# Attention of an encoder block: neighbourhood heads two slots ahead of global heads, three score tiles moved into the in-projection

## The chip, the cores and the metric

The kernel runs on one core of a Trainium2 chip. The metric is the device time of one execution in microseconds (us). Engines are named as in the profile: PE (TensorE matmul), PEld (its weight loads), DVE (VectorE), ACT (ScalarE), POOL (GpSimd) and SP (SyncE, which here only issues DMAs; SPq is its queue).

## The reference

One encoder layer, applied with the same weights to two sequences of 512 tokens and 1024 features. The 16 heads of 64 features fall into two groups that see the same normalised input:

```python
proj = rms_norm(x, norm_attn_g) @ w_in
ya = global_gqa_attention(rope(rms(qa)), rope(rms(ka)), va)      # group A: 8 heads, 2 key heads, all 512 keys
yb = neighbourhood_attention(qb, kb, vb, nat_rel_bias, rows)     # group B: 8 heads, 8 rows x 16 columns window
y = concatenate([rms_norm(ya, out_norm_a_g), rms_norm(yb, out_norm_b_g)], -1)
x = x + y @ w_out
x = x + square(relu(rms_norm(x, norm_mlp_g) @ w_up)) @ w_down
return rms_norm(x, final_norm_g)
```

Group B adds a learned relative bias to its scores before the softmax. All of it is in float32. The kernel reorders tokens by grid column, so that the window of 128 queries lies within 256 consecutive keys.

## The kernel before

The program is one block with an instruction list for each engine; semaphores join them. The order of the work is written out by hand: every engine runs its own copy of the same loop, and what it does in a pass follows from the pass number and fixed lags. A float32 product is made of three float32r products (high x high, high x low, low x high), so each weight piece is split by ACT into its high part and by DVE into its low part.

**In-projection.** Seven blocks (numbers 0 to 6) of 8 steps each. In step k PE multiplies weight piece k (`run_block`, L1172) into four or eight of the eight PSUM banks. Block 5 makes the B values of the second sequence in banks 4 to 7, block 6 those of the first in banks 0 to 3; after each, ACT moves the even banks and DVE the odd ones to `pj` (`take`). In block 6 PE also turns, after step 2, the first query pair and the keys of group A (`early_turns`); ACT and DVE split these in their steps 4 to 6 (`prep_high`, `prep_low`). They have nothing more to split for w_in after step 3.

**Attention.** A list of 75 slots, `for s in range(NSLOT)`. A tile is 128 queries of one head; there are 64 A tiles and 64 B tiles. In slot s, before the change, the stages of the two groups are these:

- Group A: `score_max(s)` on PE (L1263) gives 128x512 scores, DVE takes their row maxima (`row_max`, L2237) in the next slot and, after four tiles, writes the shifts of the head (`row_shift`, L2249). `score_turned(s-6)` on PE (L1279, L1280) makes the transposed scores with the shift in them, ACT takes the exponential (`exp_a`), `values_a(s-10)` (L1321) multiplies with the values.
- Group B: `score_b(s)` on PE (L1294) makes 128x256 scores in PSUM bank 7, from a stack of high and low parts of q and k (tile `stk`). It waits until `bias_max(s-1)` on DVE (L2264) has read the bank; `bias_max` adds the bias and takes the maximum. `exp_b(s-1)` on ACT (L1768), `turn_b(s-2)` on PE (L1306), `copy_turned(s-2)` on ACT, and `values_b(s-3)` on PE (L1343). Tiles with q = 1 or 2 read their values from `vsh`, a copy of the B values that is shifted by 64 partitions.

`b_at(s, lag)` gives the B tile that a stage with this lag handles in slot s.

The order within a PE slot is `score_turned`, `score_b`, `score_max`, `turn_b`, `values_a`, `values_b`, then the turn of a new query pair, if one is due (slots 4, 8, 16 and so on).

**Operands of group B.** POOL makes the high and low parts of two heads at a time in one staging tile (`stage(pair)`, L2427 to L2430). SP copies them to the stack of each head, four DMAs for one head (`load_stack(head)`, L758 and L759), into three rotating buffers. `stage(pair)` waits until both stacks of the pair before it have landed. SP works through its list in order:

```python
load_stack(0)            # after PE's block 5
copy_k(0); copy_q(0); copy_q(1)
sp.wait_ge(lo_split, PIECE_OUT)
load_stack(1)
sp.wait_ge(w_used, PIECE_OUT)      # PE has ended block 6
sp.wait_ge(act_evac, ACT0)         # and its four banks are in pj
sp.wait_ge(dve_evac, DVE0)
load_vsh(0, 0, A_VW, vsh_landed[0])
load_vsh(0, A_VW, TMW - TVB, vsh_rest)
for s in range(NBS):
    if s % TPB == 0 and s // TPB + 2 < NB * BH:
        load_stack(s // TPB + 2)
```

So the first two DMAs behind the wait (L783, L784) bring the `vsh` of heads 0 and 1, two more the rest, and the next four bring the stack of head 2, whose first tile is B tile 8. The s of this list on SP is only an order; SP doesn't know the slots of PE.

After the slots come the out-projection, and the MLP, which takes 700 of the 1120 us.

Of the kernel before, what the change touches and what calls it, by code (L numbers as in the profile page):

```python
# [22 lines left out]
ALU = mybir.AluOpType  # L23
ACT = mybir.ActivationFunctionType
# [7 lines left out]
NT = TOK // P  # L32
TPB = NT // NB
DT = D // P
# [23 lines left out]
KW = 256  # L58
# [3 lines left out]
B_VARIANT = [0, 1, 1, 2]  # L62
# [10 lines left out]
NA, NBS = NB * AH * TPB, NB * BH * TPB  # L73
A_ORDER = [0, 4, 1, 5, 2, 6, 3, 7]
A_HEADS = [(b, h) for b in range(NB) for h in A_ORDER]
B_HEADS = [(b, h) for b in range(NB) for h in range(BH)]
# [10 lines left out]
A_BANKS, OB_BANK, PT_BANK, PREP_BANK, OA_BANK, B_BANK = (0, 1, 2), 3, 4, 5, 6, 7  # L87
SB_SLOTS, PROB_SLOTS, PTA_SLOTS, PTB_SLOTS = 3, 3, 2 * TPB, 2
BIG = 3.0e38
# [9 lines left out]
X_SQUARES = {(0, 4): [0, 1], (0, 5): [2, 3], (1, 3): [4], (1, 4): [5], (1, 5): [6, 7]}  # L99
X_ROOTS = [(0, 5), (1, 5)]  # L100
EARLY_TURN, EARLY_HIGH, EARLY_LOW = 2, 4, 5
PREP_NO = {p: n for n, (_, p) in enumerate(PREPS)}


# [22 lines left out]


def b_at(s, lag=0):
    return s - lag if 0 <= s - lag < NBS else None  # L130


A_EVENTS = []
# [37 lines left out]
N_PJ, N_OUT = 7, 4  # L171
# [148 lines left out]
def encoder_program(nc, xs_in, xTs_in, w_in, bias_tab, w_gains, norm_mlp_gain, final_gain, qk_gains, w_out, w_up, w_down,  # L320
                    rope_c, mask_c, ident_c, ys_out, rstd_line):
    with ExitStack() as ctx:
# [784 lines left out]
        def _(pe):  # L1107
# [92 lines left out]
            def after_fm(evacs):  # L1200
                def wait(pos, bank):
                    pe.wait_ge(dve_evac, evacs + FM_BANKS.index(bank) + 1)
                return wait
# [39 lines left out]
            def early_turns(k):  # L1243

                if k == EARLY_TURN:
# [3 lines left out]
                    pe.wait_ge(rope_done, NT)  # L1249
                    for n in range(EARLY_PREPS):  # L1250
                        turn_prep(n)

            run_block(6, after_fm(16), early_turns)

            def score_max(u):
                (b, h), q = A_HEADS[u // TPB], u % TPB
# [26 lines left out]
            def score_b(n):  # L1283
                q = n % TPB
                head = n // TPB
                if q == 0:

                    pe.wait_ge(stk_landed[head % STK_SLOTS], 64 * (head // STK_SLOTS + 1))
                if n:

                    pe.wait_ge(maxB_ready, n)
                k0 = B_KEY_COL[q] * GH
                for part in (1, 2):
                    mm = nc.tensor.matmul(ps[B_BANK][:, 0:KW], stk_at(head)[:, 0, q * P:(q + 1) * P],  # L1294
                                          stk_at(head)[:, part, k0:k0 + KW], start=(part == 1), stop=(part == 2))
                mm.then_inc(sB_done, 1)

            def turn_b(n):
                pe.wait_ge(pB_ready, n + 1)
# [61 lines left out]
            for s in range(NSLOT):  # L1361
                if st_at(s) is not None:
                    score_turned(st_at(s))
                if b_at(s) is not None:
                    score_b(b_at(s))
                if smax_at(s) is not None:
                    score_max(smax_at(s))
                if b_at(s, LAG_PB) is not None:
                    turn_b(b_at(s, LAG_PB))
                if va_at(s) is not None:  # L1370
                    values_a(va_at(s))
                if b_at(s, LAG_VB) is not None:
                    values_b(b_at(s, LAG_VB))
                for n, (at, _) in enumerate(PREPS):
                    if n >= EARLY_PREPS and at == s:
                        turn_prep(n)
                if y_turn_at(s) is not None:
                    turn_y(y_turn_at(s))
# [115 lines left out]
        def _(act):  # L1494
# [187 lines left out]
            def prep_high(n, part):  # L1682
# [9 lines left out]
                if part == 1:  # L1692
                    ins.then_inc(prep_hi, 1)

            def run_blocks(i0, i1, at_end):


                for i in range(i0, i1):
                    for k in range(DT):
                        n = i * DT + k + W_SLOTS  # L1700
                        if k == DT - 1:

                            at_end(i)
                        woven(BLOCKS[i], k, square, hT_hi_of)
                        if i < NB:
                            x_steps(i, k)
                        if n >= PIECE_DOWN:
                            if n < PIECE_DOWN + 2:
                                down_high(0, 0, n - PIECE_DOWN)
                        elif i != N_PJ - 1 or n < PIECE_OUT:  # L1710
                            act_split(act, n, n % W_SLOTS, width_of(n), piece_gain(n))
                        if n == HSUM_AT + NT // 2:

                            act.wait_ge(hstat, 2 * NT)
                            nc.scalar.activation(hss[:, :, :], hss[:, :, :], ACT.Sqrt, bias=eps[:, 0:1],
                                                 scale=1.0 / HD).then_inc(hrms_ready, 1)
                            nc.scalar.activation(half_ms[:, 0:1], eps[:, 0:1], ACT.Exp)
                        if i == N_PJ + N_OUT + 1 and k in (1, 2):
                            h_high_s2(2 * k - 2)
                            h_high_s2(2 * k - 1)  # L1720
                        if i == N_PJ + N_OUT + 1 and k in (5, 6):
                            h_high_s4(2 * k - 10)
                            h_high_s4(2 * k - 9)
                        if i == N_PJ - 1 and EARLY_HIGH <= k < EARLY_HIGH + EARLY_PREPS:
                            for part in range(2):
                                prep_high(k - EARLY_HIGH, part)
# [24 lines left out]
            def exp_a(u):  # L1751
# [7 lines left out]

                    act.wait_ge(stg_ready, PAIRS // NB)  # L1760
                nc.scalar.activation(turn_slot(u), a_bank(("st", u))[:, :], ACT.Exp).then_inc(pA_ready, 1)

            def exp_b(n):
                act.wait_ge(maxB_ready, n + 1)
                if n >= PROB_SLOTS:

                    act.wait_ge(ptB_done, n - PROB_SLOTS + 1)
                nc.scalar.activation(probB[:, n % PROB_SLOTS, :], sB[:, n % SB_SLOTS, :], ACT.Exp,  # L1768
                                     bias=negmax[:, 1, n:n + 1], scale=-1.0).then_inc(pB_ready, 1)

            def copy_turned(n):
                act.wait_ge(ptB_done, n + 1)
# [87 lines left out]
        def _(dve):  # L1860
# [298 lines left out]
            def prep_low(n, part):  # L2159
# [14 lines left out]
                if part == 1:  # L2174
                    ins.then_inc(prep_lo, 1)

            def run_blocks(i0, i1, at_end):
                for i in range(i0, i1):
                    for k in range(DT):
                        n = i * DT + k + W_SLOTS  # L2180
                        if i == N_PJ + N_OUT and k == DT - 1:
                            for kt in range(4):
                                h_sum_s1(kt)
                        if k == DT - 1:

                            at_end(i)
                        woven(BLOCKS[i], k, norm, hT_lo_of)
                        if i < NB:
                            x_steps(i, k)
                        if n >= PIECE_DOWN:  # L2190
                            if n < PIECE_DOWN + 2:
                                down_low(0, 0, n - PIECE_DOWN)
                        elif i != N_PJ - 1 or n < PIECE_OUT:
                            dve_split(dve, n, n % W_SLOTS, width_of(n), piece_gain(n))
                        if i == N_PJ + N_OUT and 2 <= k < 2 + TPB:
                            h_sums_tile(TPB + k - 2)
                        if i == N_PJ + N_OUT and k == 6:
                            for kt in range(4):
                                h_sum_s4(kt)
                        if i == N_PJ + N_OUT + 1 and k == 3:  # L2200
                            h_low("S2", s2_sum, 0)
                        if i == N_PJ + N_OUT + 1 and k == 6:
                            h_low("S4", s4_sum, 1)
                        if HSUM_AT <= n < HSUM_AT + NT // 2:
                            head_sums(2 * (n - HSUM_AT))
                            head_sums(2 * (n - HSUM_AT) + 1)
                        if n == HSUM_AT + NT // 2 + 1:
                            head_reciprocals()
                        if i == N_PJ - 1 and EARLY_LOW <= k < EARLY_LOW + EARLY_PREPS:
                            for part in range(2):  # L2210
                                prep_low(k - EARLY_LOW, part)
# [39 lines left out]
                                                  over(negmax[rows, 0, u0:u0 + TPB], 2, HD), ALU.mult)  # L2251
                ins.then_inc(shift_ready, 1)

            def bias_max(n):

                (b, h), q = B_HEADS[n // TPB], n % TPB
                dve.wait_ge(sB_done, n + 1)
                if n >= SB_SLOTS:

                    dve.wait_ge(pB_ready, n - SB_SLOTS + 1)  # L2260
                if n == 0:

                    dve.wait_ge(rope_done, NT)
                nc.vector.tensor_tensor_reduce(  # L2264
                    sB[:, n % SB_SLOTS, :], ps[B_BANK][:, 0:KW], biasm[:, B_VARIANT[q], h, :],
                    scale=-1.0, scalar=BIG, op0=ALU.add, op1=ALU.min,
                    accum_out=negmax[:, 1, n:n + 1]).then_inc(maxB_ready, 1)

            outs = [0]

            def head_out(g, head):
# [27 lines left out]
            for s in range(NSLOT + 1):  # L2299
# [4 lines left out]
                if s and smax_at(s - 1) is not None:  # L2304
                    row_max(smax_at(s - 1))
                    if smax_at(s - 1) % TPB == TPB - 1:
                        row_shift(smax_at(s - 1) // TPB)
                if b_at(s) is not None:
                    bias_max(b_at(s))
                for n, (at, _) in enumerate(PREPS):  # L2310
                    if n >= EARLY_PREPS and s in (at + 2, at + 3):
# [248 lines left out]
```

## Time and profile before

| what | value |
|---|---|
| time, median of 3 runs | 1121.96 us (1121.89 to 1123.49) |
| the profiled execution's own time | 1122.3 us |
| its span | 1120.5 us |
| PE busy | 1111.2 us, 99% of the span |
| DVE, ACT, POOL busy | 760.4, 539.7, 186.5 us |
| share of PE in the chain that ended last | 98% |
| mean granted TensorE clock | 0.998 |
| in-projection, slots, out-projection | to 208.6 us, 208.6 to about 378, from there on |

The span is what the profiler recorded from the first instruction to the last; the execution's own time is 1.8 us longer. In rows of the timeline a time is the start of a piece of work and the second number its length; matmuls overlap, so that the pace of PE is read from the distance of two starts. An addition like `[0.64 <-PE ps L1112]` says that the engine was idle for 0.64 us before the row's work, and what ended this.

### The profile page before, as it was taken

Reading aid. Unit: us, or ns where it says so; the run is one execution under the profiler, and the core shown is the slowest. Engines: PE = TensorE matmul, PEld = TensorE weight load, DVE = VectorE, ACT = ScalarE, POOL = GpSimd, SP = SyncE. Lnnn points to the kernel's source line nnn. Section 1 sums busy time; section 2 is a strip of 40 time slices with the busy share of each in tenths; the row PEclk is TensorE's granted clock in tenths of the full one; section 3 lists DMA queues with packets and bytes.
Section 4 is the critical chain, followed back from the end, with each engine's and each line's share of the span. In section 5 each row is a group of like instructions: output and inputs, shape, how many; then the busy total and the mean of one; then the engine's idle time right before and its main releaser. Section 6 shows DMA issues by size and latency. Waiting matters only on the chain.

```text
span 1120.5 us, 15378 instructions
## 1 busy us (share of the span) xinstructions
PE 1111.2 (99%) x5478; PEld 921.6 (82%) x5478; DVE 760.4 (68%) x1334; ACT 539.7 (48%) x1024; POOL 186.5 (17%) x200
## 2 busy tenths in 40 slices
PE   9999999999999999999999999999999999999997
PEld 8898888799999887888888888888888888888885
DVE  4435333676667456487967948859759669589497
ACT  6621113566685536266356255255353453462556
POOL 2070893122123000201100001001001001010012
PEclk9999999999999999999999999999999999999999
DMA  9861113664444532520210221121112102102204
GB/s 297 223 139 48 47 47 104 146 144 88 95 99 119 136 109 85 169 75 11 76 57 20 75 76 38 42 72 57 38 57 75 49 28 75 65 12 75 75 19 151
DMA packets 58987, 95.69 MB, mean 85 GB/s; under 512 B 7456, under 2 KB 24864, under 8 KB 58912
## 3 DMA queue, kind: packets, MB, share of 16 engines
q1 hardware_dynamic: 58912, 94.72, 30.5%
q8 instruction: 44, 0.72, 0.3%
q14 instruction: 31, 0.25, 0.1%
HBM read 73.69 MB, written 4.20 MB: 70 GB/s over the span
## 4 chain that ended last, share of the span: by engine, by line
PE 98%; DVE 1%; ACT 0%; issue 0%; DVEq 0%; POOL 0%; ACTq 0%; POOLq 0%
PE ps L1110 27%; PE ps L1112 27%; PE ps L1111 27%; PE ps L1321 5%; PE ps L1343 2%; PE ps L1279 2%; PE ps L1280 1%; PE ps L1294 1%; PE ps L1263 1%; PE ps L1306 1%; PE ps L1020 1%; PE ps L1210 0%; PE ps L1239 0%; PE ps L1478 0%; PE ps L1358 0%; DVE xn L988 0%
## 5 line engine op out<-in xcount | busy, mean ns | idle before, releaser
L1110 PE MATMUL ps<-w_hi,uv_hi 128*128 128x512 f32 x448 | 178.5, 398 | 0.0
L1112 PE MATMUL ps<-w_hi,uv_lo 128*128 128x512 f32 x448 | 176.8, 395 | 0.0
L1111 PE MATMUL ps<-w_lo,uv_hi 128*128 128x512 f32 x448 | 176.7, 394 | 0.0
L1110 PE MATMUL ps<-hT,w_hi 128*128 128x512 f32 x416 | 164.5, 395 | 0.0
L1112 PE MATMUL ps<-hT,w_lo 128*128 128x512 f32 x416 | 164.2, 395 | 0.0
L1111 PE MATMUL ps<-hT,w_hi 128*128 128x512 f32 x416 | 164.2, 395 | 0.0
L1060 DVE SCALAR_TENSOR_TENSOR w_lo<-w_raw,w_gain,w_hi 128x512 fp32r<-128x512 f32 (+1 forms) x88 | 68.4, 781 | 139.7 <-ACT w_hi L1051 134.0
L2023 DVE TENSOR_TENSOR xr<-ps,xr 128x512 f32<-128x512 f32 x220 | 137.7, 679 | 6.5 <-PE ps L1112 5.9
L1051 ACT ACTIVATE w_hi<-w_raw,w_gain 128x512 fp32r<-128x512 f32 (+1 forms) x88 | 61.4, 703 | 165.8 <-PE ps L1112 149.7
L1110 PE MATMUL ps<-w_hi,hT 128*128 128x512 f32 (+1 forms) x316 | 118.5, 375 | 0.0
L1111 PE MATMUL ps<-w_lo,hT 128*128 128x512 f32 (+1 forms) x316 | 117.7, 373 | 0.0
L1112 PE MATMUL ps<-w_hi,hT 128*128 128x512 f32 (+1 forms) x316 | 117.5, 372 | 0.0
L2483 POOL TENSOR_TENSOR sqf<-sqf 128x512 f32<-128x512 f32 x16 | 20.4, 1293 | 496.9 <-DVE w_lo L1892 496.9
L1110 PEld LDWEIGHTS ps<-w_hi,uv_hi 128*128 128x128 f32 x448 | 84.3, 188 | 21.6 <-issue 1.4
L1111 PEld LDWEIGHTS ps<-w_lo,uv_hi 128*128 128x128 f32 x448 | 84.3, 188 | 20.4 <-issue 1.0
L1112 PEld LDWEIGHTS ps<-w_hi,uv_lo 128*128 128x128 f32 x448 | 84.3, 188 | 19.8
L1112 PEld LDWEIGHTS ps<-hT,w_lo 128*128 128x128 f32 x416 | 78.3, 188 | 18.5
L1111 PEld LDWEIGHTS ps<-hT,w_hi 128*128 128x128 f32 x416 | 78.3, 188 | 18.3
L1110 PEld LDWEIGHTS ps<-hT,w_hi 128*128 128x128 f32 x416 | 78.3, 188 | 18.2
L1906 DVE TENSOR_TENSOR uv_lo<-sqf,uv_hi 128x512 fp32r<-128x512 f32 x112 | 75.0, 710 | 7.1 <-ACT uv_hi L1599 6.4
L1524 ACT CAST w_hi<-turn 128x512 fp32r<-128x512 f32 x56 | 32.0, 619 | 97.7 <-PE ps L1112 97.7
L1599 ACT CAST uv_hi<-sqf 128x512 fp32r<-128x512 f32 x112 | 64.7, 616 | 21.5 <-DVE sqf L2011 20.0
(170 smaller groups left out, 2046.8 us busy)
## 6 DMA issues: line engine op xcount, KB each, us to landing
w_raw<-w_in SPq DMA_DIRECT2D x48, 256.0 KB
stk<-stg SPq DMA_DIRECT2D x32, 256.0 KB, 3.6
w_raw<-w_out SPq DMA_DIRECT2D x32, 256.0 KB
raw<-w_down SPq DMA_DIRECT2D x32, 256.0 KB, 2.9
turn<-w_down SPq DMA_DIRECT2D x32, 256.0 KB, 2.9
turn<-w_up SPq DMA_DIRECT2D x28, 256.0 KB, 2.9
raw<-w_up SPq DMA_DIRECT2D x28, 256.0 KB, 2.9
stk<-stg SPq DMA_DIRECT2D x32, 128.0 KB, 3.0
```

The lines of the kernel that those rows point to most:

```text
L1051: ins = nc.scalar.mul(w_hi[:, slot, 0:width], src, g)
L1060: ins = nc.vector.scalar_tensor_tensor(w_lo[:, slot, 0:width], src, g, hi, ALU.mult, ALU.subtract)
L1110: nc.tensor.matmul(out, a_hi, b_hi, start=first, stop=False, skip_group_check=onto)
L1111: nc.tensor.matmul(out, a_hi, b_lo, start=False, stop=False, skip_group_check=onto)
L1112: return nc.tensor.matmul(out, a_lo, b_hi, start=False, stop=last, skip_group_check=onto)
L1279: nc.tensor.matmul(out[:, :], k_hh[b][:, kv, keys], q_hl[:, slot, side, :], start=True, stop=False)
L1321: mm = nc.tensor.matmul(ps[a_out_bank(u // TPB)][:, q * VW:(q + 1) * VW], turn_slot(u - q + k)[:, q * P:(q + 1) * P], pj[:, b * TPB + k, c ...
L1343: mm = nc.tensor.matmul(ps[OB_BANK][:, q * VW:(q + 1) * VW], turnB[:, n % PTB_SLOTS, k * P:(k + 1) * P], v, start=(k == 0), stop=(k == nk ...
L1524: nc.scalar.copy(w_hi[:, n % W_SLOTS, :], weight(c, True, v, kt)).then_inc(hi_split, 1)
L1599: nc.scalar.copy(uv_hi[:, u_slot(c, name), kt, :], u_source(name, kt)).then_inc(uv_hi_ready, 1)
L1906: nc.vector.tensor_tensor(uv_lo[:, u_slot(c, name), kt, :], u_source(name, kt), uv_hi[:, u_slot(c, name), kt, :].bitcast(F32), ALU.subtrac ...
L2023: nc.vector.tensor_tensor(dst, ps[v % 2 * 4 + t][:, :], dst, ALU.add).then_inc(c_added, 1)
```

## The change

A constant shifts all B stages forward by two slots: B tile s+2 takes the place of B tile s in slot s, on PE, ACT and DVE. Tiles 0, 1 and 2 are too early for that: their scores are made by PE in block 6 of the in-projection, after steps 3, 5 and 6; `bias_max` of the three runs on DVE at the head of its steps 5, 6 and 7 of that block, and `exp_b(0)` on ACT at the head of step 7. No computation is added or removed. POOL's list and SP's list stay as they are.

```diff
+EARLY_B = {3: 0, 5: 1, 6: 2}
+B_AHEAD = 2
@@
 def b_at(s, lag=0):
-    return s - lag if 0 <= s - lag < NBS else None
+    return s - lag + B_AHEAD if 0 <= s - lag + B_AHEAD < NBS else None
@@ PE, early_turns(k), called after step k of block 6
+                if k in EARLY_B:
+                    score_b(EARLY_B[k])
@@ PE, the slots
-                if b_at(s) is not None:
+                if b_at(s) is not None and b_at(s) >= len(EARLY_B):
                     score_b(b_at(s))
@@ ACT, run_blocks
+                        if i == N_PJ - 1 and k == DT - 1:
+                            exp_b(0)
@@ DVE, run_blocks
+                        if i == N_PJ - 1 and k >= EARLY_LOW:
+                            bias_max(k - EARLY_LOW)
@@ DVE, the slots
-                if b_at(s) is not None:
+                if b_at(s) is not None and b_at(s) >= len(EARLY_B):
                     bias_max(b_at(s))
```

The rest of the diff moves the definitions of `exp_b`, `bias_max` and `run_block(6, ...)` to where they can be called.

PE at the end of block 6 and in slots 0 to 3, before the change:

```order
L1112 MATMUL ps<-w_hi,hT 128x512
L1294 MATMUL ps<-stk 128x256 x2
L1263 MATMUL ps<-k_hh,q_hl 128x512
L1294 MATMUL ps<-stk 128x256 x2
L1263 MATMUL ps<-k_hh,q_hl 128x512
L1294 MATMUL ps<-stk 128x256 x2
L1263 MATMUL ps<-k_hh,q_hl 128x512
L1306 MATMUL ps<-ident,probB 128x128 x2
L1294 MATMUL ps<-stk 128x256 x2
L1263 MATMUL ps<-k_hh,q_hl 128x512
L1306 MATMUL ps<-ident,probB 128x128 x2
L1343 MATMUL ps<-pj,turnB 128x65 x2
```

And now the same place (the lines of the change are up to four higher; L1296 is `score_b`, L1265 `score_max`, L1310 `turn_b`, L1347 `values_b`):

```order
L1114 MATMUL ps<-w_hi,hT 128x512
L1265 MATMUL ps<-k_hh,q_hl 128x512
L1310 MATMUL ps<-ident,probB 128x128 x2
L1296 MATMUL ps<-stk 128x256 x2
L1265 MATMUL ps<-k_hh,q_hl 128x512
L1310 MATMUL ps<-ident,probB 128x128 x2
L1347 MATMUL ps<-pj,turnB 128x65 x2
L1296 MATMUL ps<-stk 128x256 x2
L1265 MATMUL ps<-k_hh,q_hl 128x512
L1310 MATMUL ps<-ident,probB 128x128 x2
L1347 MATMUL ps<-vsh,turnB 128x65 x2
```

Slot 0 has no `score_b` any more, and the first product with `vsh` (tile 1) stands in slot 2, where it stood in slot 4.

DVE at the same place, before (L1879 moves a bank to `pj`, L2264 is `bias_max`, whose second row reads the accumulated maximum, L2237 is `row_max`):

```order
L1879 TENSOR_SCALAR pj<-ps,rstd 128x4x128 x2
L2264 ISA sB,negmax<-ps,biasm 128x256
L2264 ISA negmax 128x1
L2237 TENSOR_REDUCE negmax<-ps 128x1
L2264 ISA sB,negmax<-ps,biasm 128x256
L2264 ISA negmax 128x1
L2237 TENSOR_REDUCE negmax<-ps 128x1
```

And now (L2173 and L2177 are `prep_low` of the first keys and queries, L2193 is `bias_max`, L2260 `row_max`):

```order
L2173 TENSOR_TENSOR k_lo_0<-ps,k_hh 64x512 x2
L2193 ISA sB,negmax<-ps,biasm 128x256
L2193 ISA negmax 128x1
L2177 SCALAR_TENSOR_TENSOR q_hl<-ps,q_hl 64x512 x2
L2193 ISA sB,negmax<-ps,biasm 128x256
L2193 ISA negmax 128x1
L1885 TENSOR_SCALAR pj<-ps,rstd 128x4x128 x2
L2260 TENSOR_REDUCE negmax<-ps 128x1
L2193 ISA sB,negmax<-ps,biasm 128x256
L2193 ISA negmax 128x1
```

Three `bias_max` stand ahead of the last two banks of block 6 (the first of them just above this piece); in the slots each pass still has one `row_max` and one `bias_max`.

## Rows read from the trace of the kernel before

**Rows 1.** The page, busy time of PE.

```profile
PE 1111.2 (99%) x5478; PEld 921.6 (82%) x5478; DVE 760.4 (68%) x1334; ACT 539.7 (48%) x1024; POOL 186.5 (17%) x200
```

**Rows 2.** Busy time by stretch (columns: PE, PEld, DVE, ACT, POOL, clock, DMA, GB/s).

```profile
208.60:216.15 7.55, 6.40 (x43) 5.02 (x42) 7.26 (x21) 4.32 (x11) 3.28 (x4) 1.00 0.63 142
216.15:223.90 7.75, 7.71 (x51) 6.16 (x50) 6.96 (x19) 6.39 (x15) 0.00 (x0) 1.00 0.99 215
223.90:356.00 132.10, 132.10 (x1017) 123.54 (x1017) 91.02 (x249) 87.86 (x191) 35.13 (x32) 1.00 0.48 109
```

**Rows 3.** Waits from 208.6 to 230: us in total, times, longest.

```profile
PEld ps L1294 <- DVE negmax L2264: 2.7, 5, 1.0
...
PE ps L1294 <- DVE negmax L2264: 1.0, 2, 0.7
PEld ps L1294 <- DMA stk<-stg: 0.4, 1, 0.4
```

**Rows 4.** Timeline of PE, slots 0 to 8.

```profile
208.61 0.40 PE L1294 MATMUL ps<-stk 128*128 128x256 f32 x2
...
213.94 0.56 PE L1343 MATMUL ps<-vsh,turnB 128*128 128x65 f32 x4
214.33 0.60 PE L1239 MATMUL ps<-ident,pj 128*128 128x128 f32 x4
...
216.15 0.47 PE L1279 MATMUL ps<-q_hl,k_hh 128*128 128x512 f32 x1
...
216.70 0.40 PE L1294 MATMUL ps<-stk 128*128 128x256 f32 x2
216.94 0.40 PE L1263 MATMUL ps<-k_hh,q_hl 128*128 128x512 f32 x1
217.17 0.38 PE L1306 MATMUL ps<-ident,probB 128*128 128x128 f32 x2
217.39 0.56 PE L1343 MATMUL ps<-pj,turnB 128*128 128x65 f32 x4
217.75 0.48 PE L1279 MATMUL ps<-q_hl,k_hh 128*128 128x512 f32 x1
...
220.32 0.51 PE L1294 MATMUL ps<-stk 128*128 128x256 f32 x2
```

**Rows 5.** Timeline of DVE around the end of block 6.

```profile
200.96 1.39 DVE L2171 SCALAR_TENSOR_TENSOR q_hl<-ps,q_hl 64x512 fp32r<-64x512 f32 x2
...
208.81 0.75 DVE L1879 TENSOR_SCALAR pj<-ps,rstd 128x512 f32<-128x512 f32 x1 [0.64 <-PE ps L1112]
209.48 0.41 DVE L2264 CUSTOM_DVE_ANT_0 sB<-ps,biasm 128x256 f32<-128x256 f32 x1
...
209.82 0.69 DVE L2237 TENSOR_REDUCE negmax<-ps 128x1 f32<-128x512 f32 x1
```

**Rows 6.** Timeline of SP's queue: first vsh DMAs, first and last of stack 2.

```profile
209.71 0.63 SPq L783 DMA_DIRECT2D vsh<-pj  x1
210.38 0.61 SPq L784 DMA_DIRECT2D vsh<-pj  x1
...
212.37 0.91 SPq L758 DMA_DIRECT2D stk<-stg  x1
...
215.37 0.83 SPq L759 DMA_DIRECT2D stk<-stg  x1
```

**Rows 7.** DMA issues, time to landing: the one at 210.38, at 215.37, all stacks.

```profile
vsh<-pj SPq DMA_DIRECT2D x1, 97.5 KB, 2.3
...
stk<-stg SPq DMA_DIRECT2D x1, 256.0 KB, 4.9
...
stk<-stg SPq DMA_DIRECT2D x32, 256.0 KB, 3.6
```

**Rows 8.** Busy time by stretch, after the last matmul (columns as in rows 2).

```profile
1113.83:1116.80 2.97, 0.01 (x1) 0.00 (x0) 2.10 (x4) 0.98 (x3) 0.00 (x0) 0.99 0.99 330
...
1116.80:1120.50 3.70, 0.00 (x0) 0.00 (x0) 0.00 (x0) 0.00 (x0) 0.00 (x0) 0.50 0.68 228
```

More of the change, by code:

```diff
@@ L1251, in early_turns @@
                         turn_prep(n)
-            run_block(6, after_fm(16), early_turns)
+                if k in EARLY_B:
+                    score_b(EARLY_B[k])
             def score_max(u):
@@ L1296, in score_b @@
                 mm.then_inc(sB_done, 1)
+            run_block(6, after_fm(16), early_turns)
             def turn_b(n):
@@ L1693, in prep_high, with exp_b @@
                     ins.then_inc(prep_hi, 1)
+            def exp_b(n):
+                act.wait_ge(maxB_ready, n + 1)
+                if n >= PROB_SLOTS:
+                    act.wait_ge(ptB_done, n - PROB_SLOTS + 1)
+                nc.scalar.activation(probB[:, n % PROB_SLOTS, :], sB[:, n % SB_SLOTS, :], ACT.Exp,
+                                     bias=negmax[:, 1, n:n + 1], scale=-1.0).then_inc(pB_ready, 1)
             def run_blocks(i0, i1, at_end):
@@ L1761, in exp_a @@
                 nc.scalar.activation(turn_slot(u), a_bank(("st", u))[:, :], ACT.Exp).then_inc(pA_ready, 1)
[L1763 to L1769, printed above, removed]
             def copy_turned(n):
@@ L2175, in prep_low, with bias_max @@
                     ins.then_inc(prep_lo, 1)
+            def bias_max(n):
+                (b, h), q = B_HEADS[n // TPB], n % TPB
+                dve.wait_ge(sB_done, n + 1)
+                if n >= SB_SLOTS:
+                    dve.wait_ge(pB_ready, n - SB_SLOTS + 1)
+                if n == 0:
+                    dve.wait_ge(rope_done, NT)
+                nc.vector.tensor_tensor_reduce(
+                    sB[:, n % SB_SLOTS, :], ps[B_BANK][:, 0:KW], biasm[:, B_VARIANT[q], h, :],
+                    scale=-1.0, scalar=BIG, op0=ALU.add, op1=ALU.min,
+                    accum_out=negmax[:, 1, n:n + 1]).then_inc(maxB_ready, 1)
             def run_blocks(i0, i1, at_end):
@@ L2252, in row_shift @@
                 ins.then_inc(shift_ready, 1)
[L2254 to L2267, printed above, removed]
             outs = [0]
```

## The prediction

> **What bounds the kernel now.** I read the busy times first: PE works for 1111.2 of 1120.5 us [rows 1], so the time is PE's work plus the few places where PE waits. The table by stretch shows where the slots differ. From 223.9 to 356 PE is busy all the time (132.10 of 132.10) while DVE has 91 and ACT 88 us. In the first 7.55 us, slots 0 to 5, DVE is full (7.26) and PE is not (6.40), and in slots 6 to 9 DVE is still busy for 6.96 of 7.75 [rows 2]. The list of waits says what PE lacks there: `score_b` waits for DVE's `bias_max` seven times, 2.7 + 1.0 = 3.7 us, and once, 0.4 us, for a DMA that fills a stack [rows 3]. The timeline of PE puts that last wait at 220.32, on B tile 8, the first of head 2, in slot 8 [rows 4]. Of what this change touches, only PE's work and the 4.1 us of waits can change the end. About 0.2% of this kernel, 2.24 us, is what a measurement tells from no change.
>
> **Block 6.** Three `score_b` are added to a stretch in which PE never waits. One takes 0.24 us, from 216.70 to 216.94 [rows 4]: 3 x 0.24 = 0.7 us. Their three `bias_max` take 0.41 us each, and DVE has the room: after its last `prep_low`, which begins at 200.96 and ends at 202.35, it waits for block 6 to end [rows 5]. `prep_low` of the queries now stands behind `bias_max(1)`, so behind PE's step 5; it will end some 3 us later, at about 205.5, still before slot 0 needs it at 208.6. `exp_b(0)` and the low parts cost PE nothing.
>
> **Slots 0 to 5.** I count in time from the end of block 6, so the 0.7 us stand apart; times below are those of the trace before, and everything that hangs on the end of block 6 (the last banks, SP's `vsh`, the stack of head 2) keeps its place in that count. DVE is the bound here: it moves its last bank from 208.81 until about 209.48, and then alternates 0.41 (`bias_max`) with 0.6 to 0.69 us (`row_max`) [rows 5]. In the change it begins with `row_max(0)`, one `bias_max` less ahead of each slot: slots 2 to 5 could begin 0.3 to 0.4 us earlier. PE meanwhile also does the turns and values of two more B tiles in gaps in which it waited: one turn is 217.17 to 217.39 = 0.22, one product with the values 217.39 to 217.75 = 0.36 [rows 4], together 2 x 0.58 = 1.16 us that are missing again in the last slots, where PE is the bound. This is the whole gain that the change can have: 0.35 + 1.16, less 0.24 for the extra `score_b` within slots 0 to 5, 1.3 us.
>
> **What is late next.** The data of group B does not come two slots earlier. First `vsh`: it's issued by SP at 209.71 and 210.38, when the last bank is out, and lands 2.3 us after the second, at 212.7 [rows 6, 7]. Before, tile 1 reads it in slot 4 at 213.94 [rows 4] without a wait. Now it's read in slot 2. That slot begins when DVE has done `row_max(0)` and `bias_max(3)`, 209.5 + 0.69 + 0.41 = 210.6; `score_b`, `score_max` and the turn take 0.24 + 0.23 + 0.22, so PE stands before `vsh` at 211.3: about 1.4 us of wait. Then the stack of head 2: its first DMA is issued at 212.37, right behind those of `vsh`, its last at 215.37, and this one lands 4.9 us later, at 220.3 [rows 6, 7]. That agrees with the 0.4 us for which tile 8 waits at 220.32 [rows 3, 4]. Now tile 8 is due in slot 6. Slot 2 ends at 213.1 after its wait; slots 3 to 5 have 0.24 + 0.23 + 0.22 + 0.36 = 1.05 us of work each, slot 4 also the turn of a query pair with 0.60 [rows 4], so slot 6 begins at about 213.1 + 3.15 + 0.6 = 216.9, makes `score_turned(0)` in 0.55, and stands at 217.4 before tile 8. PE then waits until 220.3: **2.9 us**. What stands behind it on PE is all of group A. The wait in slot 2 costs nothing by itself, since both end in this one.
>
> **The sum.** Both kernels make B tile 8 at 220.3. From there on they have the same work of group B before them, and the same `values_a`. Group A of the changed kernel is two slots behind: two `score_max` more (216.94 to 217.17, 0.23 each) and two `score_turned` (216.15 to 216.70, 0.55 each) [rows 4]: 0.46 + 1.10 = 1.56 us, all of it PE work in front of a stretch that PE bounds. I take off 0.2, because DVE catches up during the wait and tile 9 no longer waits for it: 1.4 us. With the 0.7 us of block 6 the change costs **2.1 us**.  Later stacks do not wait: in the full slots, 2.5 us each, they have more than two slots to spare. At the end, from slot 62 on, slots have only A work left; PE was the bound there and stays it. The profiled execution took 1122.3 us, 0.3 above the median; 1122.3 + 2.1 = 1124.4, so I expect a median of 1121.96 + 2.1 = **1124.1**. Bounds of the unknown: the landing of stack 2 after 3.6 us, as all stacks have it at the median [rows 7], would end the wait 1.3 us earlier; a `score_b` amid the in-projection at 0.34 instead of 0.24 adds 0.3; catching up at DVE's pace adds up to 0.9. That gives the forecast's own range of +1.3 to +3.0.
>
> **A rule of the skill against this.** The last matmul ends at 1113.84, and the granted clock is still 0.99 in the next 2.97 us; then it is 0.50, which is 1.2 instead of 2.4 GHz [rows 8]. The wait that I forecast is 2.9 us, as long as that pause. The Trainium skill, "TensorE: Matmul & The Clock Gate", section "Why this matters for your kernels", asks for no such pauses between bursts of matmuls, since the chip then puts the clock back to half; by it the change would lose more than the wait. The trace agrees that an idle PE loses its clock.
>
> **Rivals.**
> - *The clock falls in the wait.* Place: tile 8, slot 6. It decides from the point where the wait gets as long as the pause at the end, 2.97 us [rows 8]. For it: my wait of 2.9 us comes behind another of 1.4. Against: `score_turned(0)` and the small slots lie between, and PE never lost its clock so far [rows 2]. How long the half clock would last no row shows. A slot without `values_a` is 216.15 to 217.75, 1.6 us [rows 4], and twice as long at half clock: one to two such slots, +1.6 to +3.2 us, I take 2.3: 2.1 + 2.3 = 4.4, 1126.4.
> - *DVE bounds the catching up.* From 220.3 DVE has two more `row_max` (0.69) and the `prep_low` pieces before it. Had PE to wait for them, 0.9 more: +3.0, 1125.0. Against: DVE had the wait to get ahead.
> - *The stack lands sooner.* With 3.6 us instead of 4.9 the wait is 1.6: +0.8, 1122.8. For it: the median of all stacks [rows 7]. Against: the same eight DMAs stand before it in the same order, and the DMA share was 0.99 [rows 2].
> - *The change does what it says,* and nothing waits on a DMA: -1.3, 1120.7. It needs stack 2 at 216; SP issues its first DMA only at 212.37 [rows 6].
>
> **How the numbers follow.** The forecast has 0.53; it straddles 2.24 us, so I give 0.29 of it to no difference and 0.24 to slower. Clock 0.15 and DVE 0.09 are slower; the sooner landing 0.13 and no wait 0.06 are within 0.2%. For faster by over 2.24 us nearly all waits of before would have to go: 0.04. In sum slower 0.48, same 0.48, faster 0.04. The range leaves out no wait, faster and the upper part of the clock rival, and goes from 1122.0 to 1126.5.
>
> **What would show it.** In the changed kernel's profile: PE's row for tile 8 with a wait of 2 to 3 us for `stk<-stg`, at about 221 us; a shorter one for `vsh` about 213.4; the waits of `score_b` for `bias_max` down from 3.7 us to under 2; block 6 ending 0.7 us later; a clock of 1.00 in the slots. The forecast is wrong if tile 8 doesn't wait, if SP's four stack DMAs start earlier than 2.6 us behind the first `vsh`, or if the clock after 221 is below 1.

## The result: 0.27% slower, and the profile after

| | before | changed |
|---|---|---|
| median of 13 runs each | 1122.66 us (1121.89 to 1123.49) | 1125.41 us (1123.96 to 1127.44) |
| ratio, 95% interval | | 1.0027 (1.0019 to 1.0034) |
| profiled execution, its span | 1122.3, 1120.5 us | 1124.4, 1122.6 us |
| first turn in block 6 to last `values_a` | 193.8 to 377.6: 183.8 us | 194.4 to 380.2: 185.8 us |

The change costs 2.75 us at the median. The profiled execution is one of the shorter of its 13 for both kernels; the 13 of the changed kernel spread over 3.5 us, those of before over 1.6. Each execution also has a mean granted clock: the changed kernel's six at 0.999 took 1125.3 to 1127.4 us, and five of its six at 0.997 only 1124.0 to 1124.6. So the executions with more clock are the longer ones, which the account below has to explain. Since the first real matmul begins anywhere from 6.1 to 7.5 us into an execution, I compare profiles by the last line of the table: from the turn of the first keys, which both kernels make at the same point of the program, to the start of the last product of group A. By this measure the change costs 2.0 us in its profiled execution.

Waits of the changed kernel from 206 to 232 us (us in total, times, longest):

```profile
PEld ps L1347 <- ACT turnB L1782: 1.4, 1, 1.4
PE ps L1347 <- DMA vsh<-pj: 1.2, 1, 1.2
...
PEld ps L1296 <- DVE negmax L2193: 0.8, 1, 0.8
...
PEld ps L1296 <- DMA stk<-stg: 0.6, 1, 0.6
...
PE ps L1296 <- DVE negmax L2193: 0.4, 1, 0.4
PE ps L1296 <- DMA stk<-stg: 0.2, 1, 0.2
```

The waits for `bias_max` are down from 3.7 us [rows 3] to 1.2, the wait for `vsh` is there with 1.2 us (1.4 forecast), but tile 8 waits for its stack only 0.2 us (0.6 by the weight load), not 2.9. The timeline of PE says why:

```profile
210.33 0.48 PE L1296 MATMUL ps<-stk 128*128 128x256 f32 x2
...
214.12 0.78 PE L1347 MATMUL ps<-vsh,turnB 128*128 128x65 f32 x4 [1.21 <-DMA vsh<-pj]
214.66 0.77 PE L1296 MATMUL ps<-stk 128*128 128x256 f32 x2
215.23 0.63 PE L1265 MATMUL ps<-k_hh,q_hl 128*128 128x512 f32 x1
...
216.79 0.77 PE L1296 MATMUL ps<-stk 128*128 128x256 f32 x2
...
219.96 0.48 PE L1281 MATMUL ps<-q_hl,k_hh 128*128 128x512 f32 x1
...
220.85 0.50 PE L1296 MATMUL ps<-stk 128*128 128x256 f32 x2 [0.19 <-DMA stk<-stg]
```

Behind the wait for `vsh`, from 214.12 on, every matmul is longer: `score_max` has 0.63 us instead of 0.40 [rows 4], and slot 3 takes 2.13 us, from 214.66 to 216.79. The table by stretch (columns as in rows 2) shows the granted clock:

```profile
213.00:214.00 1.00, 0.00 (x0) 0.00 (x0) 0.54 (x1) 0.73 (x2) 0.00 (x0) 1.00 0.79 169
214.00:215.00 1.00, 0.88 (x5) 0.91 (x6) 0.00 (x0) 0.00 (x0) 0.00 (x0) 0.72 0.97 187
215.00:217.00 2.00, 2.00 (x10) 1.82 (x10) 1.49 (x4) 0.67 (x2) 0.00 (x0) 0.50 1.03 262
217.00:218.00 1.00, 1.00 (x6) 0.82 (x6) 0.86 (x4) 0.11 (x1) 0.00 (x0) 0.57 1.01 213
218.00:220.00 2.00, 2.00 (x20) 1.92 (x18) 1.36 (x6) 1.28 (x4) 0.00 (x0) 1.00 0.98 197
```

The clock fell to 1.2 GHz at about 214.4 and rose to 2.4 GHz at about 217.9, and the slow slots filled the time in which PE would have waited for the stack (experiments 1 and 8 show that wait where the clock holds). The clock rival had the right mechanism, with the wrong place in this execution: the first pause and not the second. The stack was issued on SP as forecast, behind `vsh`, and its last DMA landed after 4.1 us (SP's queue, then the time to landing of the DMA issued at 216.72):

```profile
211.06 0.63 SPq L785 DMA_DIRECT2D vsh<-pj  x1
...
213.72 0.92 SPq L760 DMA_DIRECT2D stk<-stg  x1
...
216.72 0.79 SPq L761 DMA_DIRECT2D stk<-stg  x1
```

```profile
stk<-stg SPq DMA_DIRECT2D x1, 256.0 KB, 4.1
```

At the end of block 6 the three `score_b` cost what I gave them. Around the last one the matmuls begin at 206.93 and 207.17:

```profile
206.69 0.40 PE L1114 MATMUL ps<-w_hi,hT 128*128 128x512 f32 x1
206.93 0.40 PE L1296 MATMUL ps<-stk 128*128 128x256 f32 x2
207.17 0.39 PE L1112 MATMUL ps<-w_hi,hT 128*128 128x512 f32 x1
```

### The profile page after: what moved, and what is told of

Read it like the earlier page. It is cut to its first block, busy times and chain, and to the rows that moved or that the text cites. A ratio compares the mean times of both kernels' runs of the same rounds, so it can differ in the third digit from the quotient of the medians.

```text
span 1122.6 us, 15378 instructions
## 1 busy us (share of the span) xinstructions
PE 1112.4 (99%) x5478; PEld 923.7 (82%) x5478; DVE 764.9 (68%) x1334; ACT 539.8 (48%) x1024; POOL 187.1 (17%) x200
## 4 chain that ended last, share of the span: by engine, by line
PE 97%; DVE 1%; SPq 0%; DMA 0%; ACT 0%; issue 0%; DVEq 0%; POOL 0%; ACTq 0%; POOLq 0%
PE ps L1112 27%; PE ps L1114 27%; PE ps L1113 27%; PE ps L1325 5%; PE ps L1347 2%; PE ps L1281 1%; PE ps L1296 1%; PE ps L1282 1%; PE ps L1265 1%; PE ps L1310 1%; PE ps L1022 1%; PE ps L1212 1%; DMA stk<-stg 0%; PE ps L1482 0%; PE ps L1362 0%; PE ps L1241 0%
```

## The experiments

The theory to test has three parts by now: the late stack holds group A back; a pause of PE may be followed by half clock; and something makes some executions longer still. The rivals are that the insertion in block 6 or the clock alone is the cost.

**1. Keep PE busy in the pause at `vsh`.**

```diff
 values_b(n), PE
                 if q == 1 and h in (0, 2):
+                    if n == 1:
+                        for _ in range(5):
+                            nc.tensor.matmul(ps[PREP_BANK][:, 0:P], ones[:, :], ones[:, :], start=True, stop=True)
                     wait_vsh(pe, b, h)
```

> The changed kernel with five matmuls of ones into an unused bank in slot 2, where PE waits for vsh. They do no work; they only keep PE from standing still. Theory 1 (the end is set by the landing of head 2's stack, not by the clock): the clock stays at 1.00 in slots 3 to 5, PE reaches tile 8 about 1.5 us sooner and waits 1.5 us longer for the stack; the median stays within 0.7 us of the changed kernel's 1125.4. Rival (the fall of the clock is what costs): the time falls by 1.5 to 2 us, to about 1123.7.

Measured: 1127.01 against 1122.95 us, ratio 1.0033 (1.0021 to 1.0045). Both theories missed: the time didn't fall, and it didn't stay, it rose. The first half of theory 1 holds: no pause at `vsh`, and a pause of 2.1 us at tile 8. But then the clock falls there (timeline of PE; then the table by stretch, both of this kernel):

```profile
221.27 0.79 PE L1297 MATMUL ps<-stk 128*128 128x256 f32 x2 [2.11 <-DMA stk<-stg]
```

```profile
219.00:221.00 2.00, 0.17 (x1) 0.00 (x0) 0.35 (x1) 1.40 (x3) 0.00 (x0) 1.00 0.99 242
221.00:222.00 1.00, 0.73 (x3) 0.73 (x4) 0.00 (x0) 0.00 (x0) 0.00 (x0) 0.58 0.97 205
222.00:224.00 2.00, 2.00 (x10) 1.72 (x8) 1.81 (x4) 0.78 (x2) 0.00 (x0) 0.50 0.98 207
224.00:225.00 1.00, 1.00 (x6) 0.83 (x5) 0.06 (x1) 0.34 (x1) 0.05 (x1) 0.71 0.97 191
```

Half clock from 221.1 to 224.6 with no later wait to absorb it. Where the clock falls decides what the fall costs. It did not fall in all six executions: three have a mean clock of 0.998 and took 1126.0 to 1126.5 us, three have 0.995 to 0.997 and took 1127.6 to 1128.6. Even the first three are longer than the changed kernel's median, so the clock is not the whole of the rise; experiment 6 finds the rest.

**2. The insertion in block 6 alone.** `B_AHEAD = 0`, `EARLY_B` kept, no early `exp_b(0)`.

```diff
-B_AHEAD = 2
+B_AHEAD = 0
@@
-                        if i == N_PJ - 1 and k == DT - 1:
-                            exp_b(0)
```

> Only the first half of the change: scores, bias and maxima of tiles 0 to 2 in block 6, but all of group B in its old slots. Theory 1: 0.7 us more in block 6, and 0.3 to 0.7 us less in slots 0 to 2, which DVE bounds; vsh and the stack are needed as late as before, so no wait appears: +0.0 to +0.5 us against the kernel before. Rival (the insertion in block 6 is what costs, by disturbing the stream of matmuls or the split of the first queries): +2 us or more.

Measured: 1123.12 against 1122.95, ratio 1.0003 (0.9994 to 1.0011); turn to last `values_a` 183.9 us against 183.8. The insertion costs nothing on balance, as expected: the 0.7 us come back behind block 6. The rival falls. (Tile 8 did wait 1.2 us for its stack in the profiled execution, since PE reached it sooner, and the clock stayed at 1.00.)

**3. One slot ahead instead of two.**

```diff
-EARLY_B = {3: 0, 5: 1, 6: 2}
-B_AHEAD = 2
+EARLY_B = {3: 0, 5: 1}
+B_AHEAD = 1
```

with `bias_max` of two early tiles only, and no early `exp_b(0)`.

> Group B one slot ahead instead of two, two early tiles instead of three. Theory 1: tile 8 is due in slot 7, group A is one slot behind when the stack lands instead of two, and block 6 has two insertions (0.5 us): 0.5 + 0.8 = 1.3 us over the kernel before, half of the change's cost. vsh is read in slot 3 and waits for 0.3 us or not at all, so the clock stays at 1.00. Rival (clock): no fall, so no cost, within 0.3 us of the kernel before.

Measured: 1125.44 against 1122.95, ratio 1.0023 (1.0014 to 1.0032). It costs as much as two slots, more than both theories gave. The profile shows the pause at tile 8 (1.9 us) and half clock behind it (columns as in rows 2):

```profile
219.00:221.00 2.00, 0.26 (x2) 0.00 (x0) 1.16 (x2) 1.26 (x4) 0.00 (x0) 1.00 0.99 242
222.00:224.00 2.00, 2.00 (x9) 1.90 (x8) 1.90 (x5) 0.78 (x2) 0.00 (x0) 0.50 0.93 196
```

My 1.3 us had no term for the clock; with the 1.4 us that experiment 6 gives for it, the sum is 2.7, and turn to last `values_a` took 2.6 us more than before in this profile, where the clock fell. The one execution with a mean clock of 0.999 took 1124.3 us, 1.4 over before.

**4. The stack of head 2 sooner,** by another order on SP alone.

```diff
             load_stack(0)
+            sp.wait_ge(lo_split, PIECE_OUT)
+            load_stack(1)
             copy_k(0)
             copy_q(0)
             copy_q(1)
-            sp.wait_ge(lo_split, PIECE_OUT)
-            load_stack(1)
@@ behind the first part of vsh
+            load_stack(2)
             load_vsh(0, A_VW, TMW - TVB, vsh_rest)
             for s in range(NBS):
-                if s % TPB == 0 and s // TPB + 2 < NB * BH:
+                if s % TPB == 0 and s and s // TPB + 2 < NB * BH:
```

> The changed kernel with another order on SP alone: stack 1 ahead of the copies of k and q, and stack 2 between the two parts of vsh. The stack of head 2 should land 2.5 to 3.5 us sooner, before PE reaches tile 8. Theory 1: the wait at tile 8 is gone; 0.5 to 2 us are won over the changed kernel (how much depends on the wait for vsh, which stays, and on the clock after it). Rival (clock): the wait for vsh and the fall behind it are untouched, so the time stays within 0.5 us of the changed kernel.

Measured: 1123.37 against 1122.95, ratio 1.0006 (0.9997 to 1.0014), and so 2.0 to 2.3 us of the change's cost are gone with it (1123.37 against 1125.41 us; +0.4 over before instead of +2.75). Tile 8 no longer waits. The pause at `vsh` (1.2 us) and half clock behind it are still there in the profiled execution, and now nothing absorbs them: turn to last `values_a` 185.0 us, 1.2 over before. The other executions bear this out: the five with a mean clock of 0.998 or 0.999 took 1122.2 to 1122.8 us, no more than before, and the six with 0.996 or 0.997 took 1123.4 to 1126.4. The late stack is shown to be the larger part; the clock alone, left as it was, is not enough.

**5. Take away the pause at `vsh` only.** Query tile 3 reads its values from `pj`, so with the tiles of each head in the order 0, 3, 1, 2, `vsh` is read a slot later.

```diff
+B_Q = [0, 3, 1, 2]
@@ score_b, values_b, bias_max
-q = n % TPB
+q = B_Q[n % TPB]
```

> The changed kernel with the tiles of each B head in the order 0, 3, 1, 2 (query tile 3 reads no vsh), so that vsh is first read in slot 3. Theory now, in two parts: the late stack costs 2.1 us wherever PE waits before, and every pause of PE of 1.2 us or more is followed by half clock for about 3.4 us, which costs up to 1.7 us unless a later wait absorbs it. Here the pause at vsh goes, the whole wait (2 to 2.9 us) moves to tile 8, and the half clock stands behind it with nothing to absorb it: 1126.5 to 1127, 1 to 1.5 us slower than the changed kernel, though one of its waits was removed. Rival (waits add up, the clock doesn't matter): the same as the changed kernel or faster by up to 1.2 us.

Measured: 1127.52 against 1122.78, ratio 1.0040 (1.0028 to 1.0053). One wait fewer, and 1.5 us slower than the changed kernel by the ratios, 2.1 by the medians: the direction expected, and the time 0.5 us above the expected range. Tile 8 paused 3.4 us, half clock from about 220.8 to 227.7. So the theory's 3.4 us of half clock were too few here, 6.9 in fact. Its "every pause of 1.2 us or more" was too strong as well: the clock held behind the pause of 1.2 us in experiment 2.

**6. Keep PE busy in both pauses.** As experiment 1, and eight matmuls of ones ahead of the wait of tile 8 in `score_b`.

> As e1_fill (five matmuls of ones at the wait for vsh, which do no work), with eight more in front of the wait of tile 8. Theory: PE has no pause of over 1 us, so the clock stays at 1.00 behind tile 8; the wait for the stack itself stays as it is. The time is e1_fill's less 1.5 to 1.7 us, 1125.3, and that is the cost of the late stack alone (+2.1 to +2.4 over the kernel before). Rival (the extra time of e1_fill over the change comes from something else than the clock): 1127, as e1_fill.

Measured: 1126.22 against 1122.78, ratio 1.0030 (1.0019 to 1.0041); the expectation was 1125.3. The clock is at 1.00 throughout. From tile 8 to the last `values_a` experiment 1 needs 221.27 to 383.1, 161.8 us, and this one 221.12 to 381.5, 160.4: the half clock costs 1.4 us. But 157.3 us are needed before (220.32 [rows 4] to 377.6), and my 1.4 us for the two slots of A explain only half of those 3.1 us. The waits of this kernel from 206 to 232 us, and DVE's and POOL's timeline, show a wait that I had no term for:

```profile
PEld ps L1300 <- DVE negmax L2200: 2.1, 2, 1.8
PE ps L1300 <- DVE negmax L2200: 1.4, 1, 1.4
PEld ps L1300 <- DMA stk<-stg: 0.4, 1, 0.4
```

```profile
224.61 0.69 DVE L2267 TENSOR_REDUCE negmax<-ps 128x1 f32<-128x512 f32 x1
225.33 2.16 DVE L2279 TENSOR_TENSOR q_hd<-ident,negmax 64x256 fp32r<-64x256 f32 x2
227.52 0.42 DVE L2200 CUSTOM_DVE_ANT_0 sB<-ps,biasm 128x256 f32<-128x256 f32 x1
```

```profile
224.64 0.61 POOL L2442 CAST stg<-qkb 128x512 fp32r<-128x512 f32 x1 [12.80 <-DMA stk<-stg]
225.19 0.61 POOL L2443 CAST stg<-qkb 128x512 fp32r<-128x512 f32 x1
225.89 1.32 POOL L2444 TENSOR_TENSOR stg<-qkb,stg 128x512 fp32r<-128x512 f32 x1
```

The two instructions of `row_shift` for A head 1, which take 0.85 us together where POOL is idle, took 2.16 while POOL was making the next pair's operands: the first 0.74 beside a cast, the second 1.40 beside the tensor_tensor. Experiment 1 had the same wait of 1.4 us (its shift took 2.32), and so had experiment 5 (2.08). Before the change they lay at 221.36, 2.6 us ahead of POOL's first cast at 223.93. Group A is late by two slots and POOL is not (its staging follows the landing of stack 3), so the two meet. In the changed kernel's own profile the same row has 1.17 us at 225.06, beside a cast at 225.12.

**7. Hold POOL back.** As experiment 6, and

```diff
 stage(pair), POOL
+                if pair == 2:
+                    pool.wait_ge(shift_ready, 2)
```

> As e8_fill_twice (matmuls of ones in both pauses, which do no work), and POOL begins the staging of heads 4 and 5 only when DVE has written the shift of A head 1. In e8_fill_twice this shift took 2.16 us instead of 0.85 while POOL was casting, and PE waited 1.4 us for the bias_max behind it. Theory (the shift is slowed by POOL, and this delay is the rest of the cost): the shift takes 0.85 us again, the wait goes, the time falls by about 1.3 us to 1125.0, 2.1 us over the kernel before, the cost of the late stack alone. Rival (the shift is slow for another reason, or PE is bound by something else there): 1126.2, as e8_fill_twice.

Measured: 1124.51 against 1122.66, ratio 1.0019 (1.0010 to 1.0028). That is 1.85 us over before, where experiment 6 is 3.44 over. The shift is back at its length, POOL starts behind it (timelines of DVE and POOL):

```profile
225.76 0.85 DVE L2279 TENSOR_TENSOR q_hd<-ident,negmax 64x256 fp32r<-64x256 f32 x2
```

```profile
226.73 0.61 POOL L2444 CAST stg<-qkb 128x512 fp32r<-128x512 f32 x1 [14.28 <-DVE q_hd L2279]
```

Tile 8 to last `values_a` is 221.55 to 380.6, 159.1 us, 1.3 less than in experiment 6. What is left is the cost of the late stack alone: 1.8 us behind tile 8 and 0.4 ahead of it, turn to last `values_a` 185.9 us, 2.1 more than before.

**8. The changed kernel with POOL held back, and nothing else.**

> The changed kernel with POOL's staging of heads 4 and 5 held back as in e9_fill_hold, and nothing else. Theory: the collision of the shift with POOL falls into only some executions of the changed kernel (in its profiled one the shift took 1.17 us instead of 0.85), and it makes part of their spread from 1124.0 to 1127.4; held back, the runs should lie closer together, and the median 0.3 to 1 us below 1125.4. Rival: the same median and the same spread.

Measured: 1124.69 against 1122.66, ratio 1.0019 (1.0010 to 1.0028), runs from 1123.80 to 1126.30. That lies 0.7 us below the changed kernel, with a spread of 2.5 us instead of 3.5, but the two intervals overlap: this one supports the theory and does not show it. The executions whose clock held say more: the two at 0.999 took 1124.7 and 1125.4 us, the profiled one 1123.8, where the changed kernel's six at 0.999 took 1125.3 to 1127.4. They are few. The profiled execution is worth most. The pause at `vsh` has 1.2 us, and this time the clock stays at 1.00 behind it, so that tile 8 has to wait:

```profile
220.51 0.51 PE L1296 MATMUL ps<-stk 128*128 128x256 f32 x2 [2.02 <-DMA stk<-stg]
```

```profile
212.00:217.00 5.00, 3.74 (x30) 3.35 (x29) 3.33 (x12) 2.29 (x6) 0.00 (x0) 1.00 0.95 213
217.00:221.00 4.00, 1.99 (x14) 1.49 (x13) 1.69 (x5) 2.70 (x6) 0.00 (x0) 1.00 0.99 226
221.00:225.00 4.00, 4.00 (x31) 3.58 (x30) 3.80 (x9) 2.97 (x7) 0.00 (x0) 1.00 0.96 209
```

This is the course of the prediction: slots at full clock, then a pause at tile 8, here of 2.0 to 2.4 us. Turn to last `values_a` took 186.1 us, the changed kernel's profiled execution 185.8, though one ran 3.4 us at half clock and the other did not. In this pair a fall of the clock ahead of the landing costs nothing.

**9. The two edits without the two slots.** The kernel before with the order 0, 3, 1, 2 and SP's new order.

> The kernel before with the same two edits (order 0, 3, 1, 2; stack 2 sooner) and group B not ahead. It takes away only the 0.4 us that tile 8 waited for its stack: 0 to 0.5 us faster than the kernel before. If it is as fast as e6_both, the gain there is the edits' own and not that of the two slots.

Measured: 1122.26 against 1122.78, ratio 0.9997 (0.9988 to 1.0006); turn to last `values_a` 183.8 us, as before. By themselves they bring nothing that can be told from zero.

**10. Both edits on the changed kernel.**

> The changed kernel with the order 0, 3, 1, 2 of B tiles and with the SP order of e4_stack_sooner. Both waits for DMAs are gone, and so is the half clock: what is left is what the change was to bring, 1.3 us by my sum, so 1121.2 to 1122.0, faster than the kernel before by 1 to 1.7 us. Rival (the two slots ahead bring nothing by themselves): 1123, as before.

Measured: 1122.07 against 1122.78, ratio 0.9992 (0.9983 to 1.0001). The pause at `vsh` is gone, tile 8 waits 0.3 us, the clock stays at 1.00, and turn to last `values_a` is 183.0 us, 0.8 less than before: a gain, but short of the 1.3 us expected, and the median lies just above the expected range. Once more, to narrow it:

> e6_both again, to narrow its interval. With 0.7 us gained the first time I expect 0.5 to 1.2 us under the kernel before.

Measured: 1121.61 against 1122.66, ratio 0.9991 (0.9982 to 1.0000), and again 183.0 us. Both medians and both profiles say that this version is 0.7 to 1.1 us faster than the kernel before, and 2.8 to 3.8 faster than the changed one; against before the gain is at the edge of what can be measured, against the change it's clear.

## Why the prediction was right, and where it was off

- **The waits of before, 4.1 us:** misread, without effect. That sum adds PE's waits and those of its weight loads. Of the 3.7 for `bias_max` only 1.0 is PE's own [rows 3], and PE lacked 1.2 us of busy time in the first 7.55 [rows 2]. The sum of the forecast does not use the 4.1.
- **Block 6:** three `score_b` at 0.24 us each. Right: the matmuls stand 0.24 us apart (206.93 to 207.17), and experiment 2 shows no other cost of the insertion.
- **The gain of the two slots, 1.3 us at most:** about right, but used wrongly. It counts from the end of block 6, so that the 0.7 us of the insertion have to come off; the rival "the change does what it says" and my expectation for experiment 10 took it whole. Net, 0.6 us was to be expected, and without late data the two slots bring 0.8 (experiment 10 against 9, turn to last `values_a`; by the medians, each against its own before, 0.2 and 0.5).
- **`vsh` late by 1.4 us in slot 2:** 1.2 us.
- **The stack of head 2 is what sets the end:** right. Experiment 4 took 2 us away with SP's order alone (its shift also ends, at 225.2, just as POOL begins, so it has no collision either). By the sign I set, a wait of 2 to 3 us at tile 8, the changed kernel's own profile doesn't show it; where the clock held up to tile 8, the wait was there, 2.0 and 2.1 us of the 2.9 (experiments 8 and 1). The last DMA landed 4.6 us after its issue in these two and in experiment 7, instead of 4.9, so tile 8 came only 0.4 to 0.5 us later than before, counted from the first turn, and not 0.7. In the changed kernel's profile it was 4.1, and tile 8 came 0.1 sooner.
- **The two slots of group A behind tile 8, 1.4 us:** the term that was too small; it measured 1.8 us (experiments 7 and 8). I had taken 0.2 off for DVE catching up. In fact a weight load of `score_b` still waits 0.5 us for DVE behind tile 8, as before the change. The two errors cancel by luck: 0.7 + 1.4 was forecast, 0.4 to 0.5 + 1.8 measured, 2.1 and 2.1 to 2.3. The lower end of my own range, +1.3, follows from none of its terms: the sooner landing alone gives +0.8.
- **The forecast's median, 1124.1, against 1125.41:** before measured 0.7 higher in the larger number of runs, so the step to compare is +2.1 against +2.75 (+2.1 to +3.8 by the interval, so that the forecast lies at its lower edge). The 0.6 us between are not in the sum for the late stack, which holds in the profiles. Two mechanisms were shown that can add them in part of the executions: half clock behind the pause of tile 8, 1.4 us (one rival; it took 2.3 and 0.15), and the shift that meets POOL, up to 1.3 us (in no rival: "DVE bounds the catching up" named the engine, and said nothing of POOL). The mean clocks say which of them is the likelier. Half clock for 3.4 us lowers the mean of an execution by 0.0015 (1.7 of 1122 us), on top of what the half clock at its end takes [rows 8], so the six at 0.999 can hardly have had such a fall in the slots, and they are the long ones: their median is 1125.9, 3.2 over before, close to the 3.4 of experiment 6, where the clock held and the shift met POOL. So in about half of the executions the excess is probably the collision, and the half clock behind tile 8 explains at most one or two (1127.28 us at 0.997, as experiment 1's long ones; perhaps 1126.63 at 0.998). That is read from times and mean clocks, since only one execution of the changed kernel has a trace: it isn't shown.
- **The verdict:** I gave 0.48 to slower by over 0.2% and 0.48 to no difference, because my 2.1 us lay just under 2.24. It is slower, by 0.27% with an interval that begins at 0.19%.

The Trainium skill's advice in "TensorE: Matmul & The Clock Gate", section "Why this matters for your kernels", against pauses between bursts of matmuls was the right one to weigh. The trace agrees that the clock falls to half behind a pause, and adds that it is not the pause's length alone that decides: it fell behind 1.2 us (the changed kernel, experiment 4), and did not behind 1.2 us in experiment 2 or behind 1.2 and 2.0 us in experiment 8.

## What to carry to other kernels

When a consumer is moved ahead, look up when each of its operands lands, not only what it computes with: here the queue that brings them kept its order, and the wait it had hidden came out two slots earlier. Price such a wait by the work that falls behind it, since everything up to the landing, another wait or even half clock, is free, and everything after it counts in full where that engine is the bound. And look at what is now simultaneous on engines off the critical path: an operation that slides by 3 us can meet another engine's burst.

## What the runs showed of the hardware

- **Half clock behind short pauses.** After a pause of 1.2 us of PE the granted clock was 0.50 from 214.4 to 217.9; around the end of one of 2.1 us, from 221.1 to 224.6: 3.4 us each time (and 6.9 us behind the pause of 3.4 in experiment 5), at a cost of 1.4 us where nothing absorbed it. Equal pauses stayed without a fall in other executions. Matmuls of ones in both pauses kept the clock up: all 18 executions of experiments 6 and 7 have a mean of 0.998 or 0.999, and the profiles show no cost of these matmuls.
- **A slow DVE beside a working POOL.** A 64x256 tensor_tensor with both inputs in SBUF took 0.42 us alone, 0.74 beside POOL's cast of a 128x512 tile and 1.40 beside its tensor_tensor on such tiles (the pair 2.1 to 2.3 instead of 0.85). POOL paid too: casts took up to 0.83 us instead of 0.61, tensor_tensors 1.46 instead of 1.28. Held apart, both kept their lengths. Of the 16 pairs in an execution, 2 took over 1 us before the change and 7 after it; behind the later ones, from 228 to 366 us, no matmul waits and one weight load waits 0.2 us. The Trainium skill, "GPSIMD Engine Reference", section "Specifications", says that POOL shares its SBUF interfaces with VectorE and that they contend when a VectorE instruction has two SBUF inputs; the trace agrees.
- **The start is the largest jitter.** The first real matmul began between 6.1 and 7.5 us in the profiles, about as much as the effects looked for, so profiles had to be compared from a common point of the program.
